# Head-norm sums half a tile pair later, 528-token rows on a 1088-byte grid, plain products cut at 256

## The edit

Three things are changed. The per-head sums of pairs 0 and 1 move from behind pairs 1 and 2 into the middle of pairs 2 and 3 (those of pair 2 stay behind pair 3, those of pair 3 within the value products), while DVE does the eight final-norm products two at a time from the fifth head on, and its clearing of `hscale` ahead of the norm's chain. The rows of the 528-token half blocks lie 1088 bytes apart instead of 1056 (264 of 272 floats used). In `product`, `stats` and the pooling, 528 tokens are cut at 256: the first 256 columns go to the upper half of one PSUM bank and the other 272 to the start of the next, so that readers see one run of 528 floats; every reader drops its two-part view.

```diff
@@ -30,6 +30,8 @@
 NMETA = 16
 T1 = SEQ + NMETA
 HALF = T1 // 2
+CUT = SEQ // 2
+XROW = {T1: 272, SEQ: SEQ // 2}
 FF = 2816
 PAIRS = (2, 3, 3, 3)
 FMAX = 2 * max(PAIRS)
@@ -304,14 +306,14 @@
         zx = zone(3 * CT * SEQ * 8 + KD * SEQ * 8)
         zs = zone(KD * SEQ * 4)
 
-        xbytes = {T: 7 * KP * (T // 2) * 4 for T in (T1, SEQ)}
+        xbytes = {T: 7 * KP * XROW[T] * 4 for T in (T1, SEQ)}
         blocks, hidden, d5s, u12s, sixes, mixes = {}, {}, {}, {}, {}, {}
         for f, a_at, h_at, l_at in ((0, zx + 2 * xbytes[T1], zx, zx + xbytes[T1]),
                                     (2, zx, zx + FMAX * SEQ * 8, zx + FMAX * SEQ * 8 + xbytes[SEQ]),
                                     (4, zx, zx + KD * SEQ * 8, zx + KD * SEQ * 8 + xbytes[SEQ])):
             T = T1 if f < 2 else SEQ
-            blocks[f] = (place(f"xbH{f}", [P, 7, KP, T // 2], F32R, h_at),
-                         place(f"xbL{f}", [P, 7, KP, T // 2], F32R, l_at))
+            blocks[f] = tuple(place(f"xb{b}{f}", [P, 7, KP, XROW[T]], F32R, b_at)[:, :, :, 0:T // 2]
+                              for b, b_at in (("H", h_at), ("L", l_at)))
             hidden[f] = (place(f"aH{f}", [P, FMAX, T], F32R, a_at),
                          place(f"aL{f}", [P, FMAX, T], F32R, a_at + FMAX * T * 4))
             d5s[f] = place(f"d5s{f}", [P, KP, T // 2], F32, a_at + 2 * T * 4)
@@ -430,10 +432,7 @@
         def slot(name, T):
 
             s = C.slot.get(name, 0)
-            return ps[:, 2 * s:2 * s + 2, 0:HALF] if T == T1 else ps[:, 2 * s, 0:T]
-
-        def like(ap, T):
-            return pairs(ap) if T == T1 else ap
+            return flat(s)[:, CUT:CUT + T] if T == T1 else ps[:, 2 * s, 0:T]
 
         def halves(s, T):
 
@@ -638,11 +637,12 @@
             def product(s, T, wcol, sl, rhs, start, stop):
 
                 aH_, aL_ = rhs
-                parts = [(0, HALF), (HALF, T1)] if T == T1 else [(0, T)]
+                parts = [(0, CUT), (CUT, T1)] if T == T1 else [(0, T)]
                 wh, wl = wH[:, sl, wcol:wcol + P], wL[:, sl, wcol:wcol + P]
                 for n, (lhs, r) in enumerate(((wh, aH_), (wh, aL_), (wl, aH_))):
                     for c, (a, b) in enumerate(parts):
-                        ins = nc.tensor.matmul(ps[:, 2 * s + c, 0:b - a], lhs, r[:, a:b],
+                        to = CUT if T == T1 and c == 0 else 0
+                        ins = nc.tensor.matmul(ps[:, 2 * s + c, to:to + b - a], lhs, r[:, a:b],
                                                start=start and n == 0, stop=stop and n == 2,
                                                skip_group_check=True)
                 return ins
...
@@ -986,8 +987,10 @@
                 elif f == 1:
                     done(ins, f"{stage}:u{u}")
 
-            def mpair(u, stage, n, kwait=None):
+            def mpair(u, stage, n, kwait=None, stats_of=None):
                 for e in range(2):
+                    if e and stats_of is not None:
+                        head_stats(stats_of)
                     for ks in ((range(3), [3]) if kwait and e else (range(4),)):
                         for f in range(2):
                             quarter(u, stage, n, e, f, kwait, ks)
@@ -1010,13 +1013,11 @@
                                           hscale[0:HROWS, :], start=True, stop=True), f"hr:{f}")
 
             for n in range(4):
-                mpair(U0["qk"] + 2 * n, "qk", n, "b2" if n == 0 else None)
+                mpair(U0["qk"] + 2 * n, "qk", n, "b2" if n == 0 else None, n - 2 if n >= 2 else None)
                 if n == 0:
                     for p, src, n_ahead in (("final", ss, 0), ("b2", rl, 1)):
                         s = group(f"st:{p}", None, ahead(n_ahead))
                         stats(f"st:{p}", s, [src[:, 0:SEQ]], ones, f"ss:{p}:{KD - 1}")
-                else:
-                    head_stats(n - 1)
                 if n == 2:
                     s = group("rcol")
                     for t in range(NT):
@@ -1024,6 +1025,7 @@
                                                ones[0:1, 0:1], start=t == 0, stop=t == NT - 1,
                                                skip_group_check=True)
                     done(ins, "rcol")
+            head_stats(2)
             sl = [group(f"v:{t}") for t in range(NT)]
             for j in range(4):
                 weights(U0["v"] + j)
...
@@ -1782,7 +1784,7 @@
             def variance(p, T, n):
                 on_pe(f"st:{p}")
                 own()
-                do(V.tensor_scalar(like(var[:, 0:T], T), slot(f"st:{p}", T), 1.0 / n, EPS, ALU.mult, ALU.add),
+                do(V.tensor_scalar(var[:, 0:T], slot(f"st:{p}", T), 1.0 / n, EPS, ALU.mult, ALU.add),
                    f"rd:st:{p}")
 
             def rsqrt(r, v, s, root):
@@ -1803,7 +1805,7 @@
             def scaled(out, name, T, *names):
 
                 on_pe(name)
-                do(V.tensor_tensor(like(out, T), slot(name, T), like(rs[:, 0:T], T), ALU.mult),
+                do(V.tensor_tensor(out, slot(name, T), rs[:, 0:T], ALU.mult),
                    "rd:" + name, *names)
 
             folded = {f"gu{f}{len(PAIRS) - 1}:{it}:s0" for f in range(5) for it in range(PAIRS[-1])}
...
@@ -2170,6 +2172,8 @@
             ffn(3, ("ffn2_norm1",), "final")
 
 
+            on_pe(f"qk:u{U0['qk']}")
+            do(V.memset(f32(hscale[0:HROWS, :]), 0.0))
             variance("final", SEQ, D)
             on_pe("st:b2")
             do(V.tensor_scalar(m[:, 0, 0:SEQ], slot("st:b2", SEQ), 1.0 / D, None, ALU.mult), "rd:st:b2")
@@ -2194,14 +2198,14 @@
                 do(V.tensor_tensor(sqL[:, f % 2, :], sq[:, f % 2, 0:SEQ], f32(sqH[:, f % 2, :]), ALU.subtract),
                    f"sql:qk:{f}")
 
-            do(V.memset(f32(hscale[0:HROWS, :]), 0.0))
             for f in range(NH):
                 scaled((q2, k2)[f // 4][:, f % 4, :], f"qk:{f}", SEQ)
-
-                do(V.scalar_tensor_tensor(x2[:, f, :], x2[:, f, :], gcol("final_norm", f), ss[:, 0:SEQ],
-                                          ALU.mult, ALU.mult))
                 if f:
                     square_low(f - 1)
+                if f >= NH // 2:
+                    for d in (2 * f - NH, 2 * f - NH + 1):
+                        do(V.scalar_tensor_tensor(x2[:, d, :], x2[:, d, :], gcol("final_norm", d), ss[:, 0:SEQ],
+                                                  ALU.mult, ALU.mult))
                 if f == 5:
                     on_pe("rcol")
                     do(V.tensor_copy(small[:, 0:NT], slot("rcol", SEQ)[:, 0:NT]), "rd:rcol")
...
```

More of the change, by code:

```diff
@@ L664, in stats @@
                     T = ap.shape[1]
-                    cuts = [(0, HALF), (HALF, T1)] if T == T1 else [(0, T)]
+                    cuts = [(0, CUT), (CUT, T1)] if T == T1 else [(0, T)]
                     for c, (a, b) in enumerate(cuts):
-                        ins = nc.tensor.matmul(ps[:, 2 * s + c, 0:b - a], lhs, ap[:, a:b],
+                        to = CUT if T == T1 and c == 0 else 0
+                        ins = nc.tensor.matmul(ps[:, 2 * s + c, to:to + b - a], lhs, ap[:, a:b],
                                                start=n == 0, stop=n == len(src) - 1,
@@ L851, in _ @@
                     b0 = (P if t else 0) + o - ztok[t].start
-                    for lo, hi in ((o, min(end, HALF)), (max(o, HALF), end)):
+                    for lo, hi in ((o, min(end, CUT)), (max(o, CUT), end)):
                         if lo < hi:
-                            bank, b = (0, lo) if lo < HALF else (1, lo - HALF)
+                            bank, b = (0, CUT + lo) if lo < CUT else (1, lo - CUT)
                             ins = nc.tensor.matmul(ps[:, 2 * s + bank, b:b + hi - lo], zt[:, t, d * P:(d + 1) * P],
@@ L1435, in _ @@
                 on_pe(f"dkv:{d}")
-                fn(nc.scalar.activation(pairs(clat[:, d, :]), slot(f"dkv:{d}", T1), ACT.Copy), f"clat{d}")
+                fn(nc.scalar.activation(clat[:, d, :], slot(f"dkv:{d}", T1), ACT.Copy), f"clat{d}")
             root("dkv", T1)
@@ L1460, in _ @@
                 r = hd % 2 * DN
-                fn(nc.scalar.activation(pairs(kcat[0:DN, hd, :]), slot(f"uk:{hd // 2}", T1)[r:r + DN],
+                fn(nc.scalar.activation(kcat[0:DN, hd, :], slot(f"uk:{hd // 2}", T1)[r:r + DN],
                                         ACT.Copy), f"kplain{hd}")
@@ L1991, in ffn @@
                         if last:
-                            do(V.scalar_tensor_tensor(like(hd, T), slot(name, T), sign, like(hd, T),
+                            do(V.scalar_tensor_tensor(hd, slot(name, T), sign, hd,
                                                       ALU.mult, ALU.add), "rd:" + name, f"h:{p or 'f4out'}:{d}")
                         else:
-                            do(V.scalar_tensor_tensor(like(m[:, d % 2, 0:T], T), slot(name, T), sign,
-                                                      like(norm(f), T), ALU.mult, ALU.mult), "rd:" + name)
+                            do(V.scalar_tensor_tensor(m[:, d % 2, 0:T], slot(name, T), sign,
```

(11 more changed lines are left out.)

## What the kernel has to compute

```python
def rmsnorm(x, g):
    return x * lax.rsqrt(jnp.mean(x * x, axis=-1, keepdims=True) + EPS) * g

def swiglu(h, w_gate, w_up, w_down):
    return (jax.nn.silu(h @ w_gate) * (h @ w_up)) @ w_down

# first model, two layers (l = 0: pooling, l = 1: latent attention)
h = concatenate([meta, x])                           # 528 tokens, 1024 channels
h = h + 0.5 * swiglu(rmsnorm(h, ffn1_norm[l]), ...)  # feed-forward f0 (l = 0), f2 (l = 1)
h = h + mixer(rmsnorm(h, mix_norm[l]))               # pool, or attention
h = h + 0.5 * swiglu(rmsnorm(h, ffn2_norm[l]), ...)  # f1, f3
# after l = 0: shared keys and values from rmsnorm(h, kv_in_norm) @ w_dkv, w_uk, w_uv
x = rmsnorm(h, final_norm)[:, N_META:]

# second model
u = rms_norm(x, mix_norm_g)
q, k, v, ... = split(u @ w_in)
q = rms_norm(q.reshape(b, s, 8, 64), q_norm_g)       # one mean of squares per head and token
k = rms_norm(k.reshape(b, s, 8, 64), k_norm_g)
...                                                  # attention, convolutions, gates, f4
```

## The kernel as it stood

| | |
|---|---|
| time, median of 3 | 2459.85 us (2456.71 to 2471.16) |
| profiled execution | 2462.93 us, its span 2461.1 us |
| PE busy | 2425.6 us, 99% |
| PE weight loads busy (they overlap) | 2214.3 us, 90% |
| DVE busy | 1542.4 us, 63% |
| ACT busy | 1443.6 us, 59% |
| POOL busy | 285.9 us, 12% |
| 264-column matmuls in the blocks (L769) | 3 x 1120, mean duration 285 ns |
| 264-column matmuls in the first start of a feed-forward (L716) | 3 x 128, 291 to 295 ns |
| 264-column matmuls in `product` (L645) | 3 x 704 for down products, 3 x 48 more |
| 256-column matmuls in the blocks (L769) | 3 x 1680, mean duration 278 ns |

### Its profile

The page is one execution under the profiler, slowest core; times in us unless marked ns, Lnnn a source line. Parts: engine busy times, 40 slices in busy tenths (PEclk is TensorE's granted clock), DMA queues, the critical chain, the costliest instruction groups (busy, mean ns, idle before and its releaser), DMA issues.

```text
span 2461.1 us, 40079 instructions
## 1 busy us (share of the span) xinstructions
PE 2425.6 (99%) x16262; PEld 2214.3 (90%) x16262; DVE 1542.4 (63%) x2162; ACT 1443.6 (59%) x1901; POOL 285.9 (12%) x336
## 2 busy tenths in 40 slices
PE   8999999999999999999899999999999999999999
PEld 7999999999999899998679999977777788999998
DVE  7756656867566867565557676653777433676664
ACT  7547466555467565467565564755765465654743
POOL 1001010110111110111001110111001111110100
PEclk9999999999999999999999999999999999999999
DMA  7758593675687585688236866976556888575855
GB/s 210 173 141 197 146 223 87 172 197 136 155 205 183 144 223 127 166 212 197 54 69 155 214 154 164 232 170 141 123 119 143 189 182 195 126 186 156 205 152 149
DMA packets 245063, 404.49 MB, mean 164 GB/s; under 512 B 12384, under 2 KB 170720, under 8 KB 244880
## 3 DMA queue, kind: packets, MB, share of 16 engines
q0 software_dynamic: 47808, 174.08, 38.2%
q1 hardware_dynamic: 197072, 227.85, 29.0%
HBM read 225.73 MB, written 2.10 MB: 93 GB/s over the span
## 4 chain that ended last, share of the span: by engine, by line
PE 59%; DVE 4%; ACT 1%; DMA 1%; issue 1%; DVEq 0%; ACTq 0%; SPq 0%
PE ps L645 30%; PE ps L769 21%; PE ps L716 1%; PE ps L1036 1%; PE ps L1070 1%; PE ps L948 1%; PE ps L1083 1%; PE ps L935 1%; DVE wS L1680 1%; PE ps L1060 1%; DMA raw<-in_w_ffn_in 1%; DVE wL L1689 1%; DVE m L1995 0%; PE ps L1075 0%; DVE h L1998 0%
## 5 line engine op out<-in xcount | busy, mean ns | idle before, releaser
L769 PE MATMUL ps<-xbH,wH 128*128 128x256 f32 (+1 forms) x2800 | 786.5, 281 | 2.3 <-ACT kept L1301 1.1
L769 PE MATMUL ps<-xbH,wL 128*128 128x256 f32 (+1 forms) x2800 | 786.5, 281 | 0.0
L769 PE MATMUL ps<-xbL,wH 128*128 128x256 f32 (+1 forms) x2800 | 786.4, 281 | 0.0
L604 POOL DMA_DIRECT2D wL<-raw x332 | 285.7, 861 | 2147.9 <-ACT wL L1161 2120.6
L769 PEld LDWEIGHTS ps<-xbH,wH 128*128 128x128 f32 x2800 | 526.0, 188 | 4.0 <-issue 2.1
L769 PEld LDWEIGHTS ps<-xbL,wH 128*128 128x128 f32 x2800 | 526.1, 188 | 0.4
L769 PEld LDWEIGHTS ps<-xbH,wL 128*128 128x128 f32 x2800 | 525.9, 188 | 0.0
L1161 ACT ACTIVATE wL<-raw 128x1024 fp32r<-128x1024 f32 x332 | 349.9, 1055 | 214.9 <-PE ps L645 177.8
L1175 ACT ACTIVATE wH<-wS 128x1024 fp32r<-128x1024 f32 x200 | 212.5, 1062 | 418.5 <-DVE wS L1680 407.3
L1179 ACT ACTIVATE wH<-raw 128x1024 fp32r<-128x1024 f32 x375 | 392.5, 1047 | 77.4 <-PE ps L645 65.8
L645 PE MATMUL ps<-aH,wH 128*128 128x264 f32 (+1 forms) x1232 | 350.8, 331 | 2.6 <-DVE var L2073 1.9
(11 more groups left out here) (300 smaller groups left out, 3181.1 us busy)
## 6 DMA issues: line engine op xcount, KB each, us to landing
wL<-raw POOLq DMA_DIRECT2D x332, 512.0 KB, 5.7
raw<-in_ffn_w_gate SPq DMA_DIRECT2D x88, 512.0 KB, 5.1
raw<-in_ffn_w_up SPq DMA_DIRECT2D x88, 512.0 KB, 5.7
raw<-in_ffn_w_down SPq DMA_DIRECT2D x88, 512.0 KB, 5.6
raw<-in_w_in SPq DMA_DIRECT2D x56, 512.0 KB, 4.3
raw<-in_w_ffn_in SPq DMA_DIRECT2D x44, 512.0 KB, 5.1
raw<-in_w_ffn_out SPq DMA_DIRECT2D x22, 512.0 KB, 5.4
raw<-in_w_o SPq DMA_DIRECT2D x12, 512.0 KB, 5.4
```

The source lines that it names most:

```text
L604: nc.gpsimd.dma_start(wL[:, u % RING, :], raw[:, UNITS[u].raw % RAW, :], accum_op=ALU.add).then_inc(lo_in[u % RING], 16)
L769: ins = nc.tensor.matmul(ps[:, 2 * s + j, 0:TH], lhs, rhs, start=p in (1, 5, 2) and k == q == 0, stop=p in (2, 3, 4) and k == KP - 1 and q ...
```

## On the chip

Change in run time: -0.35%.

The kernel with the change takes 2455.81 us, median of 15 runs, against 2464.81 us for 15 of the kernel before: ratio 0.9965, 95% interval 0.9951 to 0.9979. On 2464.81 us that is 8.6 us saved, between 5.2 and 12.1.

A forecast was written before the change was run, and what follows sets the result against it. The prediction took TensorE, busy 99% of the span, to set the end. From 2459.85 us it took 6.2 for the query/key part and 4 for the 528-token work, giving about 2449 us, range 2441 to 2459.

The forecast's parts named there:

- The main cause: Query/key part: the 3.7 us wait for the low squares and the fallen clock go away; net gain 6.2 us.
- a new wait ahead of the value products: Query/key part: DVE's two products per head and its wait for the delayed sums may cost some 0.3 us.
- the squares come in time: Query/key part: sums about 5.5 us further back and final-norm products out of DVE's way, so TensorE never stops.
- The clock's price: Query/key part: work at 1.2 instead of 2.4 GHz around the wait costs 3.1 us at most, 2.8 taken.
- The row pitch: 528-token block steps: 121.8 ns could become 121.1 with rows on a 64-byte grid; 2.6 us at most, half counted.
- The missed step: 528-token plain products: 246.9 ns a pair could become 242.2 with 256 + 272 columns; 5.3 us over 1128 pairs, half counted.
- The flat reads: Reads of PSUM: they help DVE and ScalarE, which are off the path; no gain in time counted.
- The sum: Whole kernel: 2459.85 - 6.2 - 4 = about 2449 us.
- the 4: 528-token work: half of 5.3 us for 1128 pairs and 2.6 us for about 3740 block steps, counted as 4 us.

## Looking back

### Why the prediction was right, and where a step of it missed

**The main cause: TensorE no longer waits in the query/key part, and its clock no longer falls there.** Before, the head sums of the first pair stood right behind the second pair's products and waited 3.7 us for the low part of the squares, which DVE makes; the granted clock averaged 0.69 in the ten microseconds around, part of them at 1.2 instead of 2.4 GHz. With the change the windows from 1620 to 1640 us show 10.00 us of TensorE busy in each, at a clock of 1.00, and the stretch from the first query/key product to the last feed-forward takes 501.0 instead of 507.6 us. The forecast was 6.2 us for this part: 3.7 of wait and 2.8 for the clock, less 0.3 for a new wait ahead of the value products, which did not come.

**How strong the evidence is.** With this part of the change alone the kernel took 2454.82 us against 2462.02 us (ratio 0.9974, 0.9960 to 0.9989), 6.4 us less. With the row pitch alone it took 2454.96 us, 7.6 us less (4.2 to 11.3), though the trace shows only 4.2 of these. The whole change took 2455.81 us and saved 8.6. The timed runs alone can't rank the two parts; the stretches of the traces can, 6.6 us against 3.4. Why the timed saving of the pitch alone is so large stays open.

The Trainium skill says in "TensorE: Matmul & The Clock Gate", section "What's actually happening", that a half-rate clock is the default state and that activity releases it. The traces agree in direction: the clock fell only where TensorE had stood still, and rose again while it multiplied. That it stood still does not settle it, though: after a wait of 1.9 us in the third feed-forward (f2) the clock fell in the profiled execution of before (0.83 in the ten microseconds around) and stayed at 1.00 in the one with only DVE's order changed.

**It was the place of the sums, not DVE's order.** The forecast gave both as the reason that the squares come in time. In one execution each: with TensorE's order alone changed the stretch took 501.2 us; with DVE's order alone changed it took 503.5 us and TensorE still waited 2.2 us. Moved half a pair back, the sums are asked for 5.5 us later than before, and with the old order DVE was late by less: its second low square was done at 1634.91 us, some 4.5 us after the second pair's products.

**The clock's price depends on the execution.** The forecast took it at 2.8 us, out of at most 3.1 in one window. The window behind it still averaged 0.97, so 3.4 us of full clock were lost, part of them inside the wait; 6.6 us less 3.7 of wait leave 2.9. In another execution with the same wait of 3.7 us, of the kernel with only the row pitch changed, the clock averaged 0.83 instead of 0.69 and 1.00 behind it, and the stretch took 506.3 us, so the loss was 1.3 us smaller.

**The row pitch: right, and undersized.** The forecast saw that a 264-column step took more than a 256-column one by more than eight columns should cost, allowed at most 2.6 us for it, and took half, 1.3, because nothing showed that placement was its cause. It is: with the rows 1088 bytes apart each of six 504-matmul stretches fell from 61.62 to 61.05 us, with the pitch alone even to 60.76 in four of them, and the six together save 3.4 us with the whole change. It is not the 64-byte grid alone, of which the forecast spoke: at the same pitch, but with every row 32 bytes off the grid, a stretch took 61.34 us in the one execution seen, more than 61.05 and still less than the 61.62 of before, where every second row was off. The bound was too low because it took 121.8 ns from one window of 6 us, where the mean of the stretch is 61.62 / 504 = 122.3 ns. The 121.1 ns that it set as the best to be had were reached (61.05 / 504), and with the pitch alone a stretch went below them (60.76 / 504 = 120.6).

**The missed step: 256 + 272 columns are hardly cheaper than 264 + 264.** The forecast priced a pair of the plain products at 246.9 ns, from 16 pairs in one window of 4 us, and expected 242.2 after the cut: up to 5.3 us over 1128 pairs, of which it took half. Over a whole down stretch the pair costs 35.08 us / 144 = 243.6 ns before and 243.3 ns after, so there was hardly anything to win. With the cut alone the kernel took 2459.28 us against 2462.14 us (ratio 0.9989, 0.9976 to 1.0003), and its trace shows about half a microsecond. The window was not the stretch's mean, and that was the error: within one down stretch of before, 16 pairs in a row average anything from 241.4 to 246.9 ns a pair.

**The flat reads help nobody that can be seen.** They were to help DVE and ScalarE, off the path. With the cut and the flat reads alone these are busy 1542.4 and 1443.4 us, against 1542.4 and 1443.6 before.

**The sum held because the two misses cancel, and that is luck.** Forecast were 6.2 + 4 = 10.2 us, the 4 being 1.3 for the pitch and 2.65 for the cut. The traces show 6.6 in the query/key part and 3.5 by the end of the first two feed-forwards, nearly all of it from the pitch, 10.1 us together. The timed 8.6 us, with its interval of 5.2 to 12.1, agrees with both. The time itself, 2449 us, was 6.8 us too low, and 5.0 of these come from the time it started from: 2459.85 us, the median of three, where 15 executions have 2464.81.

### What to carry to other kernels

Where one engine sets the end and is busy 99% of the time, look for its few waits and for the clock behind them: 3.7 us of wait cost 6.6. Find out by how much the producer is late and move the consumer back by more than that: here this did nearly all, and the quicker producer by itself did not remove the wait. Price a step from a whole stretch and not from one window of a few microseconds: the pace inside a stretch varied by 5.5 ns a pair, and 4.7 were to be won. When single executions spread by 15 us, parts worth a few microseconds are told apart in the traces and not by timing.

### What the runs showed of the hardware that was not expected

- 256-column float32r matmuls with a weight load each run at full clock and without a gap at either 117.8 or 113.3 ns, mostly for whole stretches of 504: 59.36 or 57.12 us. Which one differs between executions and between stretches of one execution, for the same code, also in the kernels that change nothing there. It fits the spread of some 15 us between executions, since the nine such stretches are worth 2.24 us each; that it is the whole of the spread was not shown. The Trainium skill gives in "TensorE: Matmul & The Clock Gate", section "Wait — 56ns, not 53.3ns?", N / 2.4 GHz plus about 2.5 ns from start to start, an estimate of 109.2 ns for 256 columns; both measured paces are slower, and the measurement decides.
- For 264 columns the pace of the stretches of 504 repeats to 0.02 us in 61.62 from stretch to stretch and over the four profiled executions with the old rows and the old cut, but depends on how the x rows lie: 122.3 ns with rows 1056 bytes apart, 121.7 with 1088 and each 32 bytes in, 121.1 or 120.6 with 1088 and no offset.
- After the same wait of 3.7 us the clock was low for different times: 0.69 in one execution's window of ten microseconds and 0.83 in another's. After a wait of 2.2 us in two pieces it did not fall in the one execution seen. After a wait of 1.9 us in one piece, in f2, it fell in two executions (0.83 in the window of ten microseconds around) and not in a third.
